# Router choice moved into the output projection's loop, an earlier read of the block owners, and the causal mask of long blocks on VectorE

**Profile.** The page is one execution under the profiler, slowest core; times in us unless marked ns, Lnnn a source line. Parts: engine busy times, 40 slices in busy tenths (PEclk is TensorE's granted clock), DMA queues, the critical chain, the costliest instruction groups (busy, mean ns, idle before and its releaser), DMA issues.

```text
span 2188.8 us, 34749 instructions
## 1 busy us (share of the span) xinstructions
PE 2000.5 (91%) x9032; PEld 1110.8 (51%) x9032; DVE 1009.4 (46%) x2247; ACT 638.8 (29%) x1521; POOL 374.5 (17%) x542
## 2 busy tenths in 40 slices
PE   6999799899969999989979998998999699999898
PEld 3555466655535455544435554666555354445344
DVE  2489756654341111124434897566543421111253
ACT  3333355522111111131133333555221111111221
POOL 2232100021012222210022221000210122221100
PEclk9999899999979999999989998999999799999999
DMA  7011241000389999955210112410004799999422
GB/s 249 15 29 29 59 153 30 25 20 29 140 308 396 380 382 378 389 217 192 88 29 15 29 29 61 152 30 25 20 29 154 292 393 381 377 380 353 175 87 96
DMA packets 122222, 361.98 MB, mean 165 GB/s; under 512 B 18853, under 2 KB 54005, under 8 KB 105220
## 3 DMA queue, kind: packets, MB, share of 16 engines
q1 hardware_dynamic: 105028, 318.74, 40.2%
q0 software_dynamic: 14784, 33.59, 4.1%
q10 hardware_dynamic: 2304, 8.39, 0.9%
HBM read 319.50 MB, written 59.51 MB: 173 GB/s over the span
## 4 chain that ended last, share of the span: by engine, by line
PE 76%; DMA 11%; DVE 5%; issue 4%; ACT 3%; SPq 1%; DVEq 0%; POOL 0%; ACTq 0%; POOLq 0%
PE ps L1801 30%; DMA region_c<-in_moe_w_up_dram 8%; PE ps L2160 7%; PE ps L1964 5%; PE ps L1822 4%; PE ps L2156 4%; PE ps L1996 3%; PE ps L2181 3%; PE ps L1976 3%; PE ps L1770 3%; PE ps L2175 2%; PE ps L2141 2%; PE ps L1896 2%; DMA region_a<-in_moe_w_up_dram 2%; PE ps L2082 2%
## 5 line engine op out<-in xcount | busy, mean ns | idle before, releaser
L1801 PE MATMUL ps<-region_b,region_c 128*128 128x512 f32 x1024 | 451.5, 597 | 7.7 <-DVE region_c L1269 7.7
L1801 PEld LDWEIGHTS ps<-region_b,region_c 128*128 128x128 f32 x1024 | 192.8, 191 | 234.4 <-issue 233.9
L1801 PE MATMUL ps<-region_a,region_c 128*128 128x512 f32 x512 | 225.3, 594 | 0.0
L1680 DVE SCALAR_TENSOR_TENSOR region_a<-region_a,ps 128x128 f32<-128x128 f32 x66 | 23.4, 354 | 387.0 <-ACT region_a L1132 382.7
L2160 PE MATMUL ps<-region_c,region_a 128*128 128x512 f32 x336 | 148.8, 596 | 12.9 <-DMA region_c<-in_moe_w_up_dram 12.8
L1801 PEld LDWEIGHTS ps<-region_a,region_c 128*128 128x128 f32 x512 | 96.9, 191 | 118.0 <-issue 118.0
L1460 DVE TENSOR_REDUCE neg_max<-ps 128x1 f32<-128x128 f32 (+7 forms) x128 | 97.0, 758 | 109.8 <-PE ps L1967 109.0
L1964 PE MATMUL ps<-region_c 96*128 96x512 f32 (+3 forms) x384 | 146.9, 492 | 0.0
L1132 ACT ACTIVATE region_a<-ps 128x128 f32<-128x128 f32 x66 | 21.8, 330 | 364.7 <-PE ps L2160 243.5
L1976 PE MATMUL ps<-ident,region_a 128*128 128x128 f32 x576 | 91.1, 285 | 25.2 <-ACT region_a L1064 25.0
L2160 PEld LDWEIGHTS ps<-region_c,region_a 128*128 128x128 f32 x336 | 62.1, 190 | 92.9 <-issue 92.9
(11 more groups left out here) (351 smaller groups left out, 3065.4 us busy)
## 6 DMA issues: line engine op xcount, KB each, us to landing
region_c<-in_moe_w_gate_dram SPq DMA_DIRECT2D x44, 1024.0 KB
region_c<-in_moe_w_up_dram SPq DMA_DIRECT2D x44, 1024.0 KB
region_c<-in_moe_w_down_dram SPq DMA_DIRECT2D x44, 1024.0 KB
region_a<-in_moe_w_gate_dram SPq DMA_DIRECT2D x22, 1024.0 KB
region_a<-in_moe_w_up_dram SPq DMA_DIRECT2D x22, 1024.0 KB
region_a<-in_moe_w_down_dram SPq DMA_DIRECT2D x22, 1024.0 KB
region_c<-choice_outputs SPq DMA_DIRECT2D x32, 512.0 KB, 4.4
qk_heads<-gains SPq DMA_DIRECT2D x32, 384.0 KB, 3.9
```

What stands on the lines that cost most here:

```text
L1801: ins = mm(dst, lhsT[:, k, :], w[:, k, a:b], start=(k == 0), stop=(k == KD - 1))
```

**Old kernel.**

| what | value |
|---|---|
| median of 3 runs | 2188.45 us (2186.95 to 2190.23) |
| profiled execution: its own time, its span | 2190.58 us, 2188.8 us |
| granted TensorE clock, mean of the span | 0.969 |
| TensorE matmul busy | 2000.5 us (91%) |
| VectorE busy | 1009.4 us (46%) |
| ScalarE busy | 638.8 us (29%) |
| chain that ended last, by engine | PE 76%, DMA 11%, DVE 5%, issue 4%, ACT 3% |
| TensorE's wait for the exponential (L1976 after L1064), 290 to 940 us | 11.1 us, 11 times |
| TensorE's wait for the first gathered rows (L2141), layer 0 | 10.0 us |
| DMA share at 610 to 614, 614 to 618, 618 to 622, 650 to 700, 920 to 940 us | 0.00, 0.61, 0.97, 1.01, 0.99 |

**Task.**

```python
def causal_block_attention(q, k, v):
    ...
        s = jnp.einsum('bqhd,bkhd->bhqk', qi, k, preferred_element_type=jnp.float32) * scale
        qpos = bi * Q_BLOCK + jnp.arange(Q_BLOCK)
        s = jnp.where(kpos[None, :] <= qpos[:, None], s, -1e30)
        pr = jax.nn.softmax(s, axis=-1).astype(v.dtype)
    ...

def hier_moe(m, wg, bg, we, be, w_gate, w_up, w_down):
    ...
    glog = (t @ wg + bg).astype(jnp.float32)
    gprob = jax.nn.softmax(glog, axis=-1)
    g_idx = jnp.argmax(glog, axis=-1)
    ...
    elog = jnp.take_along_axis(elog, g_idx[:, None, None], axis=1)[:, 0, :]
    eprob = jax.nn.softmax(elog, axis=-1)
    topv, topi = lax.top_k(eprob, TOP_K)
    ...
        hb = jax.nn.silu(xb @ w_gate[e]) * (xb @ w_up[e])
        return (hb @ w_down[e]) * w_b[:, None]

def reference(...):
    for i in range(DEPTH):
        ...
        h = h + y @ w_o[i]
        m = rmsnorm(h, ffn_norm_g[i])
        h = h + hier_moe(m, ...)
        gate = jax.nn.sigmoid(rmsnorm(h, ple_norm_g[i]) @ ple_gate_w[i])
        e = rmsnorm(p[i] @ ple_proj_w[i], ple_post_norm_g[i])
        h = h + gate * e
```

**Change tried.** Three things change.

- The choice of experts is made for one tile at a time, in a function `choose` at the end of each step of the output projection's loop, behind the logits of the tile before. It has 15 linked instructions on 4 or 32 columns in place of 24 or so on 32 to 256 columns after the loop. What remains after the loop is the sum of the two choices (`picked`) and the weights; the exponential of the groups moves behind `e_diff`, and its sum and reciprocal behind the block counts.
- The owners of the blocks are read from PSUM and written for SyncE right behind the key, ahead of the instructions that place each token in its block.
- For blocks j of 3 and more, VectorE adds the mask to the last 128 columns in PSUM ahead of the row maximum, and TensorE leaves its mask matmul out.

```diff
+    MASKED = 3
...
-                act.wait_ge(*K_vec.after(l, "g_diff"))
-                nc.scalar.activation(rs(1, TILES, NG), rs(0, TILES, NG), ACT.Exp).then_inc(*K_act.next("g_exp"))
...
                 act.wait_ge(*K_vec.after(l, "e_diff"))
+                nc.scalar.activation(at(A, 7824, TILES, NG), at(A, 7680, TILES, NG), ACT.Exp).then_inc(*K_act.next("g_exp"))
                 nc.scalar.activation(rs(9, 2, TILES)[:, 1], rs(9, 2, TILES)[:, 0], ACT.Exp).then_inc(*K_act.next("e_exp"))
...
+            link0(v.tensor_scalar(order[:, :], iota[:, 0:NE], 1 / 64, None, ALU.mult), "order")
...
                 def row_max(hh, j):
                     v.wait_ge(*S_pe.after(hh, f"s{j}"))
+                    if j >= MASKED:
+                        own = banks(2 * (j % 2))[:, j * P:(j + 1) * P]
+                        v.tensor_tensor(own, own, mask_b[:, :], ALU.add).then_inc(*X_mask.next(f"mask{j}"))
+                        v.wait_ge(*X_mask.after(hh, f"mask{j}"))
                     v.tensor_reduce(neg_max[:, j % 2:j % 2 + 1], banks(2 * (j % 2))[:, 0:(j + 1) * P], AX.X, ALU.max,
                                     negate=True).then_inc(*X_max.next(f"max{j}"))
...
+                def sm(i):
+                    return at(A, 7872 + 8 * i, TILES)
+
+                hot1, hot2, g_gap = at(A, 7168, TILES, NE), at(A, 7424, TILES, NE), at(A, 7680, TILES, NG)
+                e_in, e_rest, cand = (at(A, 10240 + 32 * k, NE) for k in range(3))
+                g_far, g_cand = at(A, 10336, NG), at(A, 10344, NG)
+
+                def choose(t, u, i):
+                    g = TILES * l + t
+
+                    def link(ins, name):
+                        ins.then_inc(*CH_vec.next(name))
+                        v.wait_ge(*CH_vec.after(g, name))
+
+                    v.wait_ge(*G_vec.after(g))
+                    g_max, g_first, m1, i1, m2, i2 = (span(sm(k), t, 1) for k in (0, 3, 4, 5, 6, 7))
+                    gl_, el = lg[:, t, 0:NG], lg[:, t, NG:NG + NE]
+                    link(v.tensor_reduce(g_max, gl_, AX.X, ALU.max), "g_max")
+                    link(v.tensor_scalar(g_gap[:, t, :], gl_, g_max, None, ALU.subtract), "g_diff")
+                    link(v.scalar_tensor_tensor(g_cand, gl_, g_max, order[:, 0:NG], ALU.is_lt, ALU.add), "g_cand")
+                    link(v.tensor_reduce(g_first, g_cand, AX.X, ALU.min), "g_first")
+                    link(v.tensor_scalar(g_far, order[:, 0:NG], g_first, -BIG, ALU.not_equal, ALU.mult), "g_far")
+                    link(v.tensor_tensor(e_in.rearrange("p (g e) -> p g e", g=NG), el.rearrange("p (g e) -> p g e", g=NG),
+                                         g_far.unsqueeze(2).to_broadcast([P, NG, EPG]), ALU.add), "e_in")
+
+                    def largest(src, top, where, hot, n):
+                        link(v.tensor_reduce(top, src, AX.X, ALU.max), f"m{n}")
+                        link(v.scalar_tensor_tensor(cand, src, top, order[:, :], ALU.is_lt, ALU.add), f"cand{n}")
+                        link(v.tensor_reduce(where, cand, AX.X, ALU.min), f"i{n}")
+                        v.tensor_scalar(hot, order[:, :], where, None, ALU.is_equal).then_inc(*CH_vec.next(f"hot{n}"))
+
+                    largest(e_in, m1, i1, hot1[:, t, :], 1)
+                    v.wait_ge(*CH_vec.after(g, "hot1"))
+                    link(v.scalar_tensor_tensor(e_rest, hot1[:, t, :], -2 * BIG, e_in, ALU.mult, ALU.add), "rest")
+                    largest(e_rest, m2, i2, hot2[:, t, :], 2)
+
                 lag_loop(v, [(-1, norm_m), (2, later(norm(1))), (1, later(turn(1))), (3, late(conv_centre)), (-1, turn_m), (0, w_main(0)),
-                             (3, late(conv_scale)), (3, late(conv_silu)), (0, w_main(1)), (-1, g_main), (3, late(conv_out))])
+                             (3, late(conv_scale)), (3, late(conv_silu)), (0, w_main(1)), (-1, g_main), (-1, choose), (3, late(conv_out))])
                 v.wait_ge(*G_vec.before(TILES * l + TILES))
                 v.wait_ge(*CY_vec.before(TILES * l + TILES))
 
@@ -1517,44 +1560,8 @@
                     ins.then_inc(*K_vec.next(name))
                     v.wait_ge(*K_vec.after(l, name))
 
-                def sm(i):
-                    return at(cin1, 8 * i, TILES)
-
-                def bc(ap, n):
-                    return ap.unsqueeze(2).to_broadcast([P, TILES, n])
-
-                def row(n):
-                    return iota[:, 0:n].unsqueeze(1).to_broadcast([P, TILES, n])
-
-                gl_ = lg[:, :, 0:NG]
-                el = lg[:, :, NG:NG + NE]
-                link(v.tensor_reduce(sm(0), gl_, AX.X, ALU.max), "g_max")
-                link(v.tensor_tensor(rs(0, TILES, NG), gl_, bc(sm(0), NG), ALU.subtract), "g_diff")
-                v.wait_ge(*K_act.after(l, "g_exp"))
-                link(v.tensor_reduce(sm(1), rs(1, TILES, NG), AX.X, ALU.add), "g_sum")
-                link(v.reciprocal(sm(2), sm(1)), "g_w")
-
-                link(v.tensor_scalar(rs(2, TILES, NG), rs(0, TILES, NG), 0.0, 64.0, ALU.is_lt, ALU.mult), "g_miss")
-                link(v.tensor_tensor(rs(3, TILES, NG), rs(2, TILES, NG), row(NG), ALU.add), "g_cand")
-                link(v.tensor_reduce(sm(3), rs(3, TILES, NG), AX.X, ALU.min), "g_first")
-                link(v.tensor_tensor(rs(4, TILES, NG), row(NG), bc(sm(3), NG), ALU.is_equal), "g_hot")
-                link(v.tensor_scalar(rs(5, TILES, NG), rs(4, TILES, NG), 1.0, BIG, ALU.subtract, ALU.mult), "g_far")
-                link(v.tensor_tensor(rs(6, TILES, NG, EPG), el.rearrange("p t (g e) -> p t g e", g=NG),
-                                     rs(5, TILES, NG).unsqueeze(3).to_broadcast([P, TILES, NG, EPG]), ALU.add), "e_in")
-
-                def largest(src, top, where, hot, n):
-                    link(v.tensor_reduce(top, src, AX.X, ALU.max), f"m{n}")
-                    link(v.tensor_tensor(rs(7, TILES, NE), src, bc(top, NE), ALU.subtract), f"d{n}")
-                    link(v.tensor_scalar(rs(8, TILES, NE), rs(7, TILES, NE), 0.0, 64.0, ALU.is_lt, ALU.mult), f"miss{n}")
-                    link(v.tensor_tensor(rs(7, TILES, NE), rs(8, TILES, NE), row(NE), ALU.add), f"cand{n}")
-                    link(v.tensor_reduce(where, rs(7, TILES, NE), AX.X, ALU.min), f"i{n}")
-                    link(v.tensor_tensor(hot, row(NE), bc(where, NE), ALU.is_equal), f"hot{n}")
-
-                hot1, hot2, rest = rs(2, TILES, NE), rs(4, TILES, NE), rs(3, TILES, NE)
-                largest(rs(6, TILES, NE), sm(4), sm(5), hot1, 1)
-                link(v.scalar_tensor_tensor(rest, hot1, -2 * BIG, rs(6, TILES, NE), ALU.mult, ALU.add), "rest")
-                largest(rest, sm(6), sm(7), hot2, 2)
-                link(v.tensor_tensor(picked_b, hot1, hot2, ALU.add), "picked")
+                v.wait_ge(*CH_vec.before(TILES * l + TILES))
+                v.tensor_tensor(picked_b, hot1, hot2, ALU.add).then_inc(*K_vec.next("picked"))
                 e2 = rs(9, 2, TILES)
                 link(v.tensor_tensor(e2[:, 0], sm(6), sm(4), ALU.subtract), "e_diff")
...
                 link(v.scalar_tensor_tensor(keys[:, 3], keys[:, 2], 512.0, keys[:, 1], ALU.mult, ALU.add), "key")
+                owner = rs(9, TILES, NE).rearrange("p a b -> p (a b)")[0:1, 64:64 + POS].bitcast(I32)
+                v.wait_ge(*K_pe.after(l, "owners"))
+                link(v.tensor_copy(owner, ps[0:1, 6, 256:256 + POS]), "owner_f")
+                link(v.tensor_scalar(cells[0:1, 0:POS].rearrange("p (r a) -> p a r", a=2), owner.rearrange("p (a r) -> p a r", a=2),
+                                     NE - 1, None, ALU.bitwise_and), "owner_i")
...
 
-                owner = rs(9, TILES, NE).rearrange("p a b -> p (a b)")[0:1, 64:64 + POS].bitcast(I32)
-                v.wait_ge(*K_pe.after(l, "owners"))
-                link(v.tensor_copy(owner, ps[0:1, 6, 256:256 + POS]), "owner_f")
-                link(v.tensor_scalar(cells[0:1, 0:POS].rearrange("p (r a) -> p a r", a=2), owner.rearrange("p (a r) -> p a r", a=2),
-                                     NE - 1, None, ALU.bitwise_and), "owner_i")
                 link(v.tensor_tensor(shared, fields[:, 3], fields[:, 1], ALU.add), "nr_full")
...
+                v.wait_ge(*K_act.after(l, "g_exp"))
+                link(v.tensor_reduce(sm(1), at(A, 7824, TILES, NG), AX.X, ALU.add), "g_sum")
+                link(v.reciprocal(sm(2), sm(1)), "g_w")
                 v.wait_ge(*K_act.after(l, "e_exp"))
                 link(v.tensor_scalar(sm(8), e2[:, 1], 1.0, None, ALU.add), "e_den")
...
                     for c in range(0, cols, 512):
                         w = min(512, cols - c)
                         last = c + 512 >= cols
-                        mm(bank(b + c // 512, 0, w), q, k_ring[u][0:QK, c:c + w], start=True, stop=not last, skip_group_check=True)
+                        ins = mm(bank(b + c // 512, 0, w), q, k_ring[u][0:QK, c:c + w], start=True, stop=not last or j >= MASKED,
+                                 skip_group_check=True)
+                    if j >= MASKED:
```

(20 more changed lines are left out.)

**Outcome.** Change in run time: +0.62%.

| kernel | median | ratio to before, 95% interval |
|---|---|---|
| before (6 runs beside it) | 2189.63 us | 1 |
| with the change (6 runs) | 2202.65 us (2200.71 to 2206.48) | 1.0062 [1.0048, 1.0076] |

What follows compares the result with a forecast made beforehand. Each of three stages has its own limit, attention's being TensorE with waits for ScalarE mixed in; 4.5 us from the mask plus 0.6 from the owners made about 5 us faster, 2183.5 us, range 2177 to 2194.

Steps and rivals of the forecast that it cites:

- the mask: Attention: of 80 mask matmuls dropped, three in five gain some 0.09 us each, about 4.5 us.
- the owners: Logits to owners: read 4 us earlier in the chain, 1.7 us net, at most 1.7 us a layer; counted 0.3.
- the room on VectorE inside the loop: Output projection's loop: no term in the sum; only the counter-argument said middle tiles lack room for 3.5 us more.
- the delay of the choice: Behind the output projection's loop: logits, counts and gathers come about 2.3 us later in each layer.
- the case for the other side: Loop's middle tiles lack room, convolution's transposes wait about 1 us in five steps a layer, gathers delayed: 2195 us; slower 0.21.
- the choice behind the loop: Ahead of the last tile's norm: 15 links of about 0.23 us, some 3.5 us, where VectorE was free 1.23 us.
- the early choice: Behind the logits: gains almost nothing, since TensorE does the side input's projection from 592.52 to 601.87 before it counts.

**Why the prediction was wrong.**

The forecast was 2183.5 us, 5 us less than before; the kernel took 2202.65 us, 13 us more.

**The main cause.** The loss is the choice of experts tile by tile in the output projection's loop. With that part alone the kernel took 2210.67 us, some 20 us more than before (ratio 1.0089); with that part alone taken out of the change it took 2181.83 us, less than before (0.9965). The three parts add up: 1.0089 for the choice, 0.9993 for the mask alone and 0.9977 for the owners alone make 1.0059, and the whole change measured 1.0062.

**The step that failed: the room on VectorE inside the loop.** The forecast put the delay of the choice at 2.3 us a layer, all behind the loop, and even that entered its sum (4.5 us for the mask, 0.6 for the owners) only as a deduction from the owners' 4 us. The sum has no term for the loop, and gives no reason why VectorE should have room there. A loop without room it named only as the case for the other side, with 2195 us. That case came, and was larger: 5.7 us a layer in the loop, from the first to the last addition to h (129.82 to 135.55 us), and 4.4 us behind it, up to the last tile's logits (11.13 to 15.56). In those steps the trace before shows no wait of TensorE for VectorE, but that is not room: what counts is the order on VectorE. The choice stood ahead of the convolution's output; behind that output hang ScalarE's squares, GpSimd's rstd (one over the root of their mean) and a norm, and behind this norm stand, in VectorE's program, the copies of transposed tiles, the centring and the silu that TensorE needs. In the step at 512 us the output came 4.2 us late. VectorE had waited 1.74 us ahead of the copies, so these and the silu came 2.4 us late; the silu had been ready 1.3 us early, and TensorE now waited 0.94 us for it.

The 5.7 us are 1.9 us of waits for the silu in two steps, 1.4 us of waits for the norm of the sum, and 2.5 us of longer busy time, most of it a fall of TensorE's clock: with the choice alone the loop took 136.46 us in the layer where the clock fell and 134.72 in the one where it did not, with the same waits. The case for the other side had five waits of 1 us for the convolution; that these come to nearly the same sum is luck. With the choice moved behind the convolution's output, and the last but one tile's out of the loop, the waits for the silu and the fall of the clock were gone and the loop took 132.47 us. So about half of the loss in the loop is shown to hang on the place. The rest (2.7 us) stayed, 1.8 us of it as waits for the norm that still stood behind the choice; whether place or amount of work makes them is open.

**The mis-sized term: the choice behind the loop.** The mechanism was forecast: the last tile's norm stands behind the choice of the tile before. With only that choice moved behind the norm, the stretch from the last addition to h to the last logits fell from 15.56 to 11.70 us and the ratio from 1.0062 to 1.0032. The size was off. I took 15 links of 0.23 us, 3.5 us, less 1.2 us of free time, 2.3 us; the norm came 3.9 us later (6.33 us behind the end of the addition to h, 2.45 before). In the loop the 15 links took 4.61 us (585.92 to 590.53), behind the loop 3.70 (599.65 to 603.35): inside it the same links follow one another more slowly. What makes the gaps longer there was not measured.

**Why tile by tile costs VectorE more.** The old chain worked on all eight tiles at once: a maximum over 256 columns took 0.42 us, the same over 32 columns now takes 0.19. An eighth of the columns costs nearly half of the time, and there are eight of them. VectorE's busy time in the loop rose from 59.45 to 77.25 us a layer, while the chain that was taken off behind the loop was 8.4 us long (592.27 to 600.69). An operation on two float32 tensors took 0.42 us over 256 columns (594.54) and 0.19 over 32 (592.49) in the kernel before. The Trainium skill, in "VectorE: DVE Perf Modes", section "The TRN2 errata — SBUF-src ops pay a fixed extra latency per instruction", gives (N+151)/0.96 ns for the float32 addition of two tensors with N columns, measured there at 512 and 2048. An estimate by it is 424 ns for 256 columns and 191 ns for 32, and this trace agrees.

**Right: the early choice gains nothing behind the logits.** TensorE is in the side input's projection there for 9.24 us (9.35 before), and the key, the last link ahead of the owners, came 16.72 us behind the logits in place of 16.83.

**Too high: the mask.** I took 0.09 us for three masks in five, some 4.5 us in all. Attention got shorter by 1.4 and 1.6 us in its two layers, 3.0 in all, and with the mask alone the time moved by a ratio of 0.9993 [0.9982, 1.0004], which can't be told from nothing. Over all 80 masks, 3.0 us are 0.04 us each; if three in five count, 0.06, the distance from the start of a mask matmul to the next start before the change (420.18 to 420.24), and not the 0.09 that I had estimated above it. How many of them count was not measured. The step of block 3 is one that gains nothing: TensorE comes to its transposes 0.06 us sooner and waits that much longer for the exponential (from the transpose behind the scores to the next transposes 0.33 us, 419.22 to 419.55, in place of 0.27, 420.24 to 420.51).

**Too low: the owners.** I allowed them 1.7 us a layer at most and counted 0.3. Alone they brought a ratio of 0.9977 [0.9966, 0.9988], about 5 us, and 2.4 us a layer in the trace, of which the other traces bear out the first layer's (from the key to the end of the experts 347.9 to 349.3 us with early owners, 350.3 to 350.7 with late ones). I had looked only at the stream of weights, and charged the gathers with the delay of the choice; with the loads started 3.8 us sooner the first gather landed 6.69 us after its issue in place of 7.84. That is about half of the 2.4 us; where the rest comes from was not followed.

**Open.** With the last but one tile's choice behind the last norm, and every choice behind the convolution's output, the median was 2192.93 us, while the execution that left the trace took 2188.41 us. Where the median's other 4.5 us go is not known. With the choice put back the trace's execution lies 4 us above its median (2185.89 and 2181.83), and a part whose instructions no variant changes took 395.9 to 400.7 us in the traces, so a difference of this size needs no cause in the variant.

**What to carry to other kernels.**

Before work is moved into a loop "because its engine is idle there", follow what stands behind the new place in that engine's order: the room is the reserve along that order up to the critical engine (here 1.74 us ahead of the copies and 1.3 us at the silu, against an output that came 4.2 us late; and 1.2 us ahead of the last norm, against 4.6 us of choice), not the sum of the idle time. Cutting one chain of instructions on wide tiles into eight chains on narrow tiles multiplies its fixed part; the gain has to be a wait that ends sooner, and here another engine's work filled that wait anyway. The change held a small part worth keeping, the early read of the owners, and only taking the parts one by one showed it.

**What the runs showed of the hardware.**

A short wait of TensorE can cost more than its length. In the kernel after the change TensorE waited 0.94 us for the silu, and within 2 us its granted clock fell (the wait; then stretches of 1 us: stretch, length, busy time and count of PE, PEld, DVE, ACT and POOL, granted clock, DMA share, GB/s):

```profile
489.75 0.44 PE L1879 MATMUL ps<-ident,region_b 128*128 128x128 f32 x2 [0.94 <-DVE region_b L1385]
```

```profile
490.00:491.00 1.00, 1.00 (x12) 1.00 (x10) 0.29 (x1) 0.77 (x2) 0.00 (x0) 1.00 0.00 0
491.00:492.00 1.00, 1.00 (x10) 1.00 (x9) 0.00 (x0) 1.00 (x4) 0.07 (x1) 0.77 0.00 0
492.00:493.00 1.00, 1.00 (x4) 0.82 (x4) 0.35 (x2) 0.05 (x1) 0.68 (x2) 0.50 0.00 0
...
494.00:495.00 1.00, 1.00 (x2) 0.44 (x2) 0.67 (x4) 0.00 (x0) 0.00 (x0) 0.52 0.00 0
495.00:496.00 1.00, 1.00 (x3) 0.38 (x2) 0.66 (x4) 0.00 (x0) 0.00 (x0) 1.00 0.00 0
```

From 492 to nearly 495 TensorE ran at 0.50, that is 1.2 GHz of 2.4, though it was busy all the time. The four matmuls of the convolution's pointwise product took 2.05 us there, 1.11 at full clock. The second layer shows the same behind its wait of 0.96 us: 0.50 from 1588 to 1590. But the wait of 0.94 us that ended at 529.74 was followed by no fall (1.00 from 531 to 540), so such a wait can bring the fall and need not. The Trainium skill, in "TensorE: Matmul & The Clock Gate", section "Part 1: The HAM clock gate (the "warmup" mystery)", says that the throttled state is the default and that activity releases it; the two levels in these rows are those it names, and no run here shows which state is the default.

Over the eight traces, the loop ran six times with waits for the silu, and in five of these the clock fell to 0.50 once; it ran ten times without such waits, and in none of these did it fall. Between the two layers of the kernel with the choice alone, the waits for the silu are the same (2.3 us, three times), and only the first has a fall (at 534 to 537 us). Their loops, the first and then the second layer:

```profile
450.87:587.33 136.46, 132.26 (x477) 72.43 (x475) 77.22 (x191) 26.94 (x67) 20.96 (x34) 0.99 0.09 35
1555.72:1690.44 134.72, 130.52 (x477) 71.69 (x475) 77.19 (x191) 26.94 (x67) 20.96 (x34) 1.00 0.09 36
```

The same 477 matmuls took 1.74 us more of busy time, and the loop is longer by as much: one such fall cost nearly twice the wait in front of it.
